# A gated decoder layer on eight cores: phase 1 in 256-token tiles, in steps of two channel chunks

### Which function is being tuned?

```python
D_MODEL, SEQ, P_DIM, LRU_C = 1024, 2048, 256, 8.0   # x: (16, 2048, 1024) f32; IN_COLS = 5120
def rg_lru(x, w_a, b_a, w_x, b_x, lam):              # 8 heads of 128 channels
    r = sigmoid(block_diag_linear(x, w_a, b_a))
    i = sigmoid(block_diag_linear(x, w_x, b_x))
    log_a = -LRU_C * r * softplus(-lam)
    a, mult = exp(log_a), sqrt(-expm1(2.0 * log_a))
    u = mult * (i * x)
    return linear_recurrence(a, u)                   # h[t] = a[t] * h[t-1] + u[t], an associative scan
def reference(x, p, ...):
    h = rmsnorm(x, norm_g)
    xa, ga, xb, gb, ma, mb = split(h @ w_in, [1024, 2048, 2560, 3072, 4096])
    xa = causal_depthwise_conv(xa, conv_w, conv_b)   # 4 taps
    ya = rg_lru(xa, ...) * silu(ga)
    yb = multiscale_pool(xb, pool_w, pool_scale) * silu(gb)   # causal means of 2, 4, 8, 16, then 4 group products
    merged = sigmoid(ma) * (ya @ w_proj_lru) + sigmoid(mb) * (yb @ w_proj_pool)
    x = x + merged @ w_out
    x = x + sigmoid(rmsnorm(x, ple_norm_g) @ w_ple_gate) * (p @ w_ple_proj)
    return rmsnorm(x, final_g)
```

### What was edited?

Phase 1 takes 16 tiles of 256 tokens, each in four steps of two channel chunks (64 steps, 6 more to drain). One step runs the front of step q, the `ga` projection, the recurrence and `ya` of step q-2 and the merge of step q-6. Matmuls have 256 columns instead of 128, and a bank holds two chunks. Eight PSUM banks go round in phase 1; the transposes' banks and six others belong to phase 2. The host hands over a transposed x, a transposed p, and weights in blocks; the normalised h is made on VectorE from the transposed x and the reciprocal root, which goes through memory to be spread over partitions, and TensorE's transposes of h and p are gone. Weights are loaded in pairs of chunks in the order of use. `exp(2z)` is now the square of `exp(z)`, and the scale of z goes into ScalarE's Exp. `w_out` has its own place and is loaded before phase 1 ends. Phase 2's arithmetic is as before.

```diff
-T = 128
+T = 256
+NQ = 4 * NT
+MLAG = 6
+GLAG = 2
+LAST = NQ + MLAG
+NB1, NB2 = 8, 6
...
+def ring1():
+    place = {}
+    for q in range(LAST):
+        names = []
+        if q < NQ: names.append(("xa", q))
+        if 0 <= q - GLAG < NQ: names.append(("ga", q - GLAG))
+        if 0 <= q - MLAG < NQ: names.append(("ma", q - MLAG))
+        if q < NQ: names.append(("cv", q))
+        if 0 <= q - MLAG < NQ: names.append(("mb", q - MLAG))
+        if q < NQ: names.append(("xb", q // 2) if q % 2 == 0 else ("gb", q // 2))
+        if q % 2 == 0 and 0 <= q // 2 - 1 < NQ // 2: names.append(("pw", q // 2 - 1))
+        if q < NQ: names += [("r", q), ("i", q)]
+        if 0 <= q - MLAG < NQ: names += [("pl", q - MLAG), ("pp", q - MLAG)]
+        for name in names: place[name] = len(place)
...
 GpSimd: loads of phase 1
+                def load_f(blk, s):
+                    e.dma_start(out=w_f[:, blk:blk + 2], in_=w_in_d[blk:blk + 2].rearrange("b p k n -> p b k n")).then_inc(s, 16)
+                load_f(XA, d_xa[0])
+                load_f(XB, d_xb[0])
...
+                for i in range(4):
+                    for half, s in ((0, d_ma), (8, d_mb)):
...
 TensorE: the order of a step
+                        project("xa", q, w_f, XA + 2 * s, hT[j % 3], 8)
+                        project("ga", p, w_f, GA + 2 * (p % 4), hT[p // 4 % 3], 8)
+                        project("ma", n, w_m, 2 * (n % 4), hT[n // 4 % 3], 8)
...
+                        e.wait_ge(a_xs, q + 1)
+                        for c in range(2):
+                            for tap in range(4):
+                                ins = e.matmul(bank[:, c, :], lhsT=dg[:, tap, 2 * s + c, :], rhs=xs[q % 3][:, c, tap:tap + T],
...
+                        project("mb", n, w_m, 8 + 2 * (n % 4), hT[n // 4 % 3], 8)
+                        project("xb", q // 2, w_f, XB + 2 * (q // 2 % 2), hT[j % 3], 8)
+                        project("gb", q // 2, w_f, GB + 2 * (q // 2 % 2), hT[j % 3], 8)
...
+                        e.wait_ge(a_xcb, q + 1)
...
+                        project("pl", n, w_pl, 2 * (n % 4), ya[jm % 2], 8)
+                        project("pp", n, w_pp, 2 * (n % 4), yb[jm % 2], 4)
 ScalarE, in a step
+                    if q % 2 == 0 and q >= 2 and q <= NQ:
+                        for i in (q - 2, q - 1):
+                            e.wait_ge(p_cl, i + 1)
+                            e.activation(out=flat(be[i % 3]), in_=flat(be[i % 3]), func=AF.Sqrt, scale=-1.0,
...
+                            e.activation(out=ba[q % 3][:, c, :], in_=ba[q % 3][:, c, :], func=AF.Exp,
+                                         scale=col(CH + 2 * s + c), bias=col(CH + 2 * s + c)).then_inc(a_a, 1)
...
+                        e.activation(out=flat(be[q % 3]), in_=flat(ba[q % 3]), func=AF.Square).then_inc(a_e2, 1)
 VectorE
+                        e.scalar_tensor_tensor(out=hT[j % 3][:, 2 * i + c, :], in0=xT[k % 3][:, c, :],
+                                               scalar=col(G1 + 2 * i + c), in1=rbc[j % 2][:], op0=ALU.mult,
...
+                            e.tensor_tensor_scan(out=be[p % 3][:, c, :], data0=ba[p % 3][:, c, :], data1=bx[p % 3][:, c, :],
```

More of the change, by code:

```diff
@@ L26 @@
[L26 to L50, removed]
@@ L53, in build_program @@
-def build_program(debug=False):
+NB1, NB2 = 8, 6
+XA, GA, XB, GB = 0, 8, 16, 20
+CW, CB, BA, BX, LAM, PSC, G1 = 0, 32, 40, 48, 56, 64, 68
+NCST = 76
+HBA, HBX, HPSC, CH, MH, TMP = 76, 84, 92, 96, 104, 105
+def ring1():
+    place = {}
+    for q in range(LAST):
+        names = []
+        if q < NQ:
+            names.append(("xa", q))
+        if 0 <= q - GLAG < NQ:
+            names.append(("ga", q - GLAG))
+        if 0 <= q - MLAG < NQ:
+            names.append(("ma", q - MLAG))
+        if q < NQ:
+            names.append(("cv", q))
+        if 0 <= q - MLAG < NQ:
+            names.append(("mb", q - MLAG))
+        if q < NQ:
+            names.append(("xb", q // 2) if q % 2 == 0 else ("gb", q // 2))
+        if q % 2 == 0 and 0 <= q // 2 - 1 < NQ // 2:
+            names.append(("pw", q // 2 - 1))
+        if q < NQ:
+            names += [("r", q), ("i", q)]
+        if 0 <= q - MLAG < NQ:
+            names += [("pl", q - MLAG), ("pp", q - MLAG)]
+        for name in names:
+            place[name] = len(place)
+    return place
@@ L54, in build_program, with ring2 @@
+def ring2():
+    place = {}
+    for t in range(NU + 2):
+        if t < NU:
+            place["d0", t] = len(place)
+            place["d1", t] = len(place)
+        if t >= 2:
+            for name in ("g0", "e0", "g1", "e1"):
+                place[name, t - 2] = len(place)
+    return place
+def build_program():
     nc = bass.Bass("TRN2", target_bir_lowering=False)
@@ L62, in build_program @@
[L62 to L68, removed]
@@ new lines, in build_program @@
+        stat2 = sb("stat2", [128, 4, NU], F32)
+        w_m = sb("w_m_sb", [128, 16, 8, 128], BF16)
+        w_pl = sb("w_pl_sb", [128, 8, 8, 128], BF16)
+        w_pp = sb("w_pp_sb", [128, 8, 4, 128], BF16)
+        hT = [sb("hT%d" % i, [128, 8, T], BF16) for i in range(3)]
+        ya = [sb("ya%d" % i, [128, 8, T], BF16) for i in range(2)]
+        yb = [sb("yb%d" % i, [128, 4, T], BF16) for i in range(2)]
+        tha = sb("tha", [128, 2, T], F32)
+        thb = sb("thb", [128, 2, T], F32)
+        mT = [sb("mT%d" % i, [128, 2, T], BF16) for i in range(2)]
@@ L122, in build_program @@
             carry = sb1("carry", [128, NSEQ, 8], F32)
[L123 to L127, removed]
+            bank1 = [ps1("ps%d" % i, [128, 2, T], F32) for i in range(NB1)]
         with ExitStack() as s2:
             sb2 = lambda name, shape, dty: s2.enter_context(nc.sbuf_tensor(name, shape, dty))
+            ps2 = lambda name, shape, dty: s2.enter_context(nc.psum_tensor(name, shape, dty))
             w_out = sb2("w_out_sb", [128, 8, D], BF16)
@@ L141, in build_program @@
[L141 to L158, removed]
@@ L166, in build_program @@
[L166 to L172 removed]
+            x1nT = [sb2("x1nT%d" % i, [128, 8, U], BF16) for i in range(3)]
@@ new lines, in build_program @@
+            pT = [sb2("pT%d" % i, [128, 2, U], BF16) for i in range(3)]
+            bank2 = [ps2("qs%d" % i, [128, 512], F32) for i in range(NB2)]
+            tp = [ps2("tp%d" % i, [128, 8, U], BF16) for i in range(2)]
+        full1 = sems("ps_full", NB1)
+        full2 = sems("qs_full", NB2)
+        d_cst, d_xin, d_rst = sem("d_cst"), sem("d_xin"), sem("d_rst")
+        d_xa, d_ga, d_xb, d_gb = sems("d_xa", 4), sems("d_ga", 4), sems("d_xb", 2), sems("d_gb", 2)
+        d_wa, d_wx, d_pw = sem("d_wa"), sem("d_wx"), sem("d_pw")
@@ new lines, in build_program @@
+        d_xr, d_mi, d_pT, d_y = sems("d_xr", 5), sems("d_mi", 3), sems("d_pT", 3), sems("d_y", 5)
+        v_x1, a_s2, p_r2, v_n2, pe_t2, a_t2 = [sem(n) for n in "v_x1 a_s2 p_r2 v_n2 pe_t2 a_t2".split()]
+        a_th, v_th, v_x2, a_s3, p_r3, v_y = [sem(n) for n in "a_th v_th v_x2 a_s3 p_r3 v_y".split()]
+        use1, use2 = ring1(), ring2()
+        emptied1 = {}
+        for q in range(NQ):
+            emptied1["xa", q] = a_xs, q + 1
+            emptied1["ga", q] = v_tg, q + 1
+            emptied1["cv", q] = a_xc, 2 * q + 2
+            emptied1["r", q] = a_thr, 2 * q + 2
+            emptied1["i", q] = a_thi, 2 * q + 2
+            emptied1["ma", q] = a_tm, 2 * q + 1
+            emptied1["mb", q] = a_tm, 2 * q + 2
+            emptied1["pl", q] = v_ma, q + 1
+            emptied1["pp", q] = v_mb, q + 1
@@ new lines, in build_program @@
+        for g in range(NQ // 2):
+            emptied1["xb", g] = a_xb, g + 1
+            emptied1["gb", g] = v_sg, g + 1
+            emptied1["pw", g] = v_yb, 2 * g + 2
+        by_place1 = {n: name for name, n in use1.items()}
+        emptied2 = {}
+        for t in range(NU):
+            for h in range(2):
+                emptied2["d%d" % h, t] = v_x1, 2 * t + h + 1
+                emptied2["g%d" % h, t] = a_th, 2 * t + h + 1
+                emptied2["e%d" % h, t] = v_th, 2 * t + h + 1
@@ new lines, in build_program, with filled1, claim1, filled2 @@
+        by_place2 = {n: name for name, n in use2.items()}
+        def filled1(e, what, i):
+            u = use1[what, i]
+            e.wait_ge(full1[u % NB1], u // NB1 + 1)
+            return bank1[u % NB1]
+        def claim1(e, what, i):
+            u = use1[what, i]
+            if u >= NB1:
+                s, n = emptied1[by_place1[u - NB1]]
+                e.wait_ge(s, n)
+            return bank1[u % NB1], full1[u % NB1]
+        def filled2(e, what, t):
+            u = use2[what, t]
+            e.wait_ge(full2[u % NB2], u // NB2 + 1)
+            return bank2[u % NB2]
@@ L174, in col, with emptied_by_phase1, claim2 @@
+        def emptied_by_phase1(e, b):
+            s, n = emptied1[by_place1[max(u for u in by_place1 if u % NB1 == b)]]
+            e.wait_ge(s, n)
+        def claim2(e, what, t):
+            u = use2[what, t]
+            if u >= NB2:
```

(259 more changed lines are left out.)

954 lines of the change are left out of this document (385 added, 569 removed).

### What did one profiled run look like?

One profiled execution on the slowest core, in us unless ns is written; L12 is line 12 of the kernel. 1 busy time (PEld: TensorE's weight loads), 2 busy tenths in 40 slices (PEclk: granted clock), 3 DMA queues, 4 the chain that ended last, 5 costly groups with the idle time before them and its releaser, 6 DMA issues.

```text
span 1383.2 us, 42888 instructions; the slowest of 8 cores (1372.3 to 1383.2 us)
## 1 busy us (share of the span) xinstructions
PE 1155.4 (84%) x16704; PEld 1000.1 (72%) x16704; DVE 830.1 (60%) x1428; ACT 801.5 (58%) x1636; POOL 268.7 (19%) x698
## 2 busy tenths in 40 slices
PE   2311999899999899999899999899997399999995
PEld 2311998899998899999899998898997244444442
DVE  0031566666666565666666666666665257777776
ACT  0022676567776567777667776656775145555554
POOL 5000112111212111211111221211211012222221
PEclk9555999999999999999999999999999799999998
DMA  9999400001000001000001000001000734544451
GB/s 135 136 163 126 79 26 25 25 31 43 25 25 25 25 25 48 26 25 26 25 25 48 25 25 25 26 25 42 31 10 9 268 124 168 181 170 169 175 186 77
DMA packets 56520, 99.41 MB, mean 72 GB/s; under 512 B 16896, under 2 KB 31232, under 8 KB 56064
## 3 DMA queue, kind: packets, MB, share of 16 engines
q1 hardware_dynamic: 39392, 77.65, 17.4%
q0 software_dynamic: 16928, 19.01, 10.6%
HBM read 90.48 MB, written 29.88 MB: 87 GB/s over the span
## 4 chain that ended last, share of the span: by engine, by line
PE 31%; DVE 27%; ACT 13%; issue 13%; SPq 4%; DMA 4%; POOL 4%; another core or an unknown queue 2%; DVEq 1%; ACTq 1%; POOLq 0%
PE ps L422 9%; DVE e L740 7%; PE ps L468 6%; PE ps L483 6%; ACT thr L595 5%; PE ps L430 4%; SPq L226 4%; DVE yaT L748 3%; DVE za L768 3%; DMA cst<-ple_norm_g 3%; DVE xc L733 3%; ACT e L606 2%; ACT thi L600 2%; ACT hb L514 2%
## 5 line engine op out<-in xcount | busy, mean ns | idle before, releaser
L378 PE MATMUL ps<-hT,w_in_sb 128*128 128x128 bf16 x10240 | 596.4, 221 | 38.4 <-DMA w_in_sb<-w_in 17.2
L378 PEld LDWEIGHTS ps<-hT,w_in_sb 128*128 128x128 bf16 x10240 | 582.8, 99 | 48.0 <-issue 48.0
L422 PE MATMUL ps<-yaT,w_pl_sb 128*128 128x128 bf16 x2048 | 128.0, 222 | 64.5 <-DVE yaT L748 64.5
L422 PEld LDWEIGHTS ps<-yaT,w_pl_sb 128*128 128x128 bf16 x2048 | 119.3, 99 | 69.1 <-issue 69.0
L523 ACT ACTIVATE hT<-tp 128x1024 bf16<-128x1024 bf16 x32 | 32.8, 1024 | 230.2 <-PE tp L368 230.2
L350 POOL TENSOR_SCALAR e<-e 128x1024 f32<-128x1024 f32 x32 | 52.1, 1627 | 468.0 <-ACT e L606 468.0
L468 PE MATMUL ps<-w_out_sb,mIn 128*128 128x512 bf16 x512 | 119.7, 389 | 21.3 <-DMA mIn<-m_scr 21.3
L483 PE MATMUL ps<-w_pg_sb,x1nT 128*128 128x512 bf16 x512 | 120.9, 379 | 3.2 <-ACT pT L629 3.2
L347 POOL COPY carry<-e 128x1 f32<-128x1 f32 x256 | 56.7, 221 | 262.2 <-DVE e L740 239.6
L468 PEld LDWEIGHTS ps<-w_out_sb,mIn 128*128 128x128 bf16 x512 | 49.7, 100 | 77.8 <-issue 27.1
L740 DVE TENSOR_TENSOR_SCAN e<-za,carry,xc 128x128 f32<-128x128 f32 x256 | 99.7, 462 | 7.6 <-DVE xc L733 7.6
(11 more groups left out here) (98 smaller groups left out, 1714.4 us busy)
## 6 DMA issues: line engine op xcount, KB each, us to landing
xin<-x SPq DMA_DIRECT2D x32, 512.0 KB, 4.1
xr<-x SPq DMA_DIRECT2D x32, 512.0 KB, 3.6
y<-xr SPq DMA_DIRECT2D x32, 512.0 KB, 2.9
w_in_sb<-w_in POOLq DMA_DIRECT2D x10, 1024.0 KB, 47.3
m_scr<-mT SPq DMA_DIRECT2D x32, 256.0 KB, 2.2
mIn<-m_scr SPq DMA_DIRECT2D x32, 256.0 KB, 3.9
pin<-p SPq DMA_DIRECT2D x32, 128.0 KB, 3.8
w_pl_sb<-w_proj_lru POOLq DMA_DIRECT2D x1, 2048.0 KB, 109.2
```

The lines of the kernel that those rows point to most:

```text
L378: ins = e.matmul(bank[:, q * 128:(q + 1) * 128], lhsT=w_in[:, k, col0 + q * 128:col0 + (q + 1) * 128], rhs=hT[j % 2][:, k, :], start=(k == ...
L422: ins = e.matmul(bank[:, q * 128:(q + 1) * 128], lhsT=w_pl[:, k, o * 128:(o + 1) * 128], rhs=yaT[b][:, k, :], start=(k == 0), stop=(k == 7))
```

### How fast was the old version?

| | before |
|---|---|
| time, median of 3 (lowest, highest) | 1385.65 us (1384.67, 1385.79) |
| the profiled execution's own time | 1384.74 us |
| its span, slowest core (fastest core) | 1383.2 us (1372.3) |
| busy: TensorE, VectorE, ScalarE, GpSimd | 1155.4, 830.1, 801.5, 268.7 us |
| granted TensorE clock, mean | 0.949 |
| DMA: moved, by GpSimd's cast queue | 99.41 MB, 19.01 MB |
| chain that ended last: TensorE, VectorE, ScalarE, issue | 31%, 27%, 13%, 13% |

### Faster or slower?

Slower: a run takes 5.0% more time than it did.

The kernel after takes 1455.89 us (median), the kernel before beside it 1385.16 us: a ratio of 1.0504, 95% interval [1.0482, 1.0525]. The change makes the kernel slower by 5%; 1195 us had been forecast. The profiled execution took 1452.86 us, with a span of 1451.3 us. In some executions the cores of one die ran at a lower granted clock (one of the four of the kernel after, 1544 us); ratios and intervals leave these out, medians do not.

What follows compares the result with a forecast made beforehand. Phase 1 was taken as bound by TensorE at its steady pace. Head 50, tiles 830, new waits 35, turn 5, phase 2 280 and tail 10 sum to 1210 us, taken as 1195, range 1140 to 1260.

Steps and rivals of the forecast that it cites:

- the term for new waits: Phase 1: new, smaller waits from ScalarE's and VectorE's work and PSUM bank turnover, 0.5 us a step, 35 us.
- the 50 us charged for the head: Start of the kernel: 50 us charged against a dense TensorE while first weights load, some at a low clock.
- A matmul of 256 columns at no more than twice the 56.4 ns of one of 128, and so 52 us a tile: Phase 1: 468 matmuls per 256 tokens take about 52 us, where two tiles took 58.6; 16 tiles make 830 us.
- Phase 2 in 280 us and a tail of 10: Phase 2: loses 64 transposes of p, keeps its matmuls, so 280 us of 310, then a tail of 10 us.
- The row of 310 us: Phase 2 before the change: profile stretch of 310 us with 276.04 busy, from which the 280 us was taken.
- The waits for the scratch at the turn to phase 2: Between phases 1 and 2: waits for the scratch shrink from 21.3 us to about 5.
- the step from the sum of 1210 to 1195: Whole kernel: forecast set at 1195 us instead of the summed 1210, as twice 56.4 ns is an upper bound.
- The named way to be slower: Phase 1: in-order convolution-ScalarE-gate chain with table loads holds TensorE 4 us in each of 64 steps, about 1420 us; slower 0.04.

### Why was the prediction wrong?

The forecast was 1195 us, the kernel took 1455.9 us. **The cause is one thing that the sum had no term for: the way through memory that the norm's reciprocal root takes.** To spread the root over partitions, the kernel writes 1 KB per tile in 256 pieces of 4 bytes and reads it back, and VectorE, then TensorE, wait for it. With that way left out, and with it h's whole wait for its root, the kernel took 1254.2 us, 202 us less; with the way and its waits kept but written as two pieces of 512 bytes, 1286.8 us. So 169 of the 202 us belong to the form of the write.

- **The step that failed** is the term for new waits, "0.5 us a step, 35 us", and the 50 us charged for the head: neither has anything for the root's way. The chain of the new h was never followed: load x, squares on ScalarE, root on GpSimd, write, read, product on VectorE. The new waits were found by going through the engines' busy time and the PSUM banks, and a latency between engines shows in neither. In the kernel's code it could be seen: a DMA marked `allow_slow_non_contiguous`, whose landing SyncE waits for, and a VectorE program in which the product for the next tile stands ahead of the recurrence.
- **Where the 202 us lay** (198.6 between the two profiled spans). In the head, the kernel after does 426 matmuls in its first 200 us, the one without the way 957. The remaining matmuls up to phase 2 take 135.7 ns each (958.1 us for 7062) against 116.6 (761.2 us for 6531). So 531 x 116.6 ns = 62 us are lost in the head and 7062 x 19.1 ns = 135 us behind it.
- **The clock takes a share of that.** In a stretch of the even pace, the kernel after has a granted clock of 0.94 and TensorE is busy 115.5 ns per matmul (252.97 us for 2190); without the way it is 1.00 and 109.8 ns. So 5.7 of the 19.1 ns are the clock. Its levels are 2.4 and 1.2 GHz, and here it falls when TensorE has worked and then stands: from 164 us on TensorE stood, the granted clock of the next 8 us was 0.61, and of the 40 us after that 0.50. (Before its first product the rows show 1.00.) A wait of 7.9 us at the even pace thus cost more than its length: 16 matmuls behind it took 3.18 us, where 16 others of the same product took 1.91 (start, length, what, and in brackets the wait before it):

```profile
510.81 1.91 PE L474 MATMUL ps<-ya,w_pl_sb 128*128 128x256 bf16 x16
...
531.75 3.18 PE L474 MATMUL ps<-ya,w_pl_sb 128*128 128x256 bf16 x16 [7.89 <-DVE thg L839]
```

- **A matmul of 256 columns at no more than twice the 56.4 ns of one of 128, and so 52 us a tile,** was right, once the root's way is left out: 109.8 ns, and 53.4 us a tile with its waits, where the forecast had 54 with them. (468 matmuls of 112.8 ns are 52.8 us, so 16 tiles would have been 845 us by that bound, not 830; the rounding did no harm.) So the wider matmuls, the lag of six steps and the eight banks do what was expected of them.
- **Phase 2 in 280 us and a tail of 10** came out: 293 us. But this was luck in part. The row of 310 us that it was worked out from starts 32 us before the first product with `w_out`. From that product on the kernel before took 291 us, so the transposes of p that went have gained nothing there.
- **The waits for the scratch at the turn to phase 2** were to shrink from 21.3 to about 5 us and did not: they are 19.2 us, and 18.2 without the root's way.
- **The 50 us lost in the head** were too little even without the root's way. That kernel's first 200 us hold 957 matmuls, 109 us at the even pace of 114.1 ns, so 91 us are lost. Of the 59 us that separate 1254 from 1195, 41 are this, and 15 are the step from the sum of 1210 to 1195, which had been taken off because twice 56.4 ns is an upper bound.
- **The named way to be slower** (ScalarE's chain with its table loads, 1420 us) came near the time, but that was chance: the cause is another. With the square root, and so every one of its 64 table loads, left out, the kernel took 1457.9 us, so none of them is on the path. And with the root's way left out and that chain kept whole, a tile takes 53.4 us.

What the two remedies do differs by stage. With the whole chain of the root one tile earlier, and the slow write as it was, the kernel took 1373.0 us and a tile 56.4 us instead of 64.1: at the even pace it is nearly enough to start early, since a way of 20 to 30 us is hidden in a tile of 55. In the head it is not: that run did 451 matmuls in 200 us, hardly more than 426. My reading is that the first tiles have nothing to hide the way behind. There the write's form counts twice, since while the small pieces are under way the weights hardly move either. Of the kernel after, the stretch from 94 to 106 us, within its second write (busy us of each engine with counts, then clock, DMA share, GB/s):

```profile
94.00:106.00 12.00, 8.01 (x71) 6.49 (x68) 0.60 (x1) 11.37 (x21) 0.94 (x3) 1.00 0.71 9
```

The DMA engines are 71% busy and move 9 GB/s, while weights are still to come; the 34 us before moved 183 GB/s, and in the same 12 us the kernel without the way moved 200. In its first 60 us the kernel after moved 7.09 MB, with the write in two pieces 10.29 MB, without it 10.65 MB.

The 33 us between 1286.8 and 1254.2 us lie in the head, where VectorE still waits three times for the root, 78.7 us in all. The longest of these waits, 43.8 us, is for the third write, which takes 45 us even in two pieces. Meanwhile the casts of weights take 93.6% of the DMA engines' time, the last of them those of `w_out` and `w_ple_gate`, which only phase 2 needs, and the load of x just ahead in the queue takes 38.4 us. That these casts hold it is read from the trace; no run moved them. Open is also why the 256-piece write makes the read behind it slower.

### What carries over to other kernels?

When a change moves a value from one engine's layout to another's through memory, follow that value from its first input to its first reader and price the way as a latency, from rows, before adding up busy time: here 1 KB in each of 16 tiles cost 202 us. Count the pieces of such a DMA, not its bytes, and start it a whole tile ahead: fewer pieces gained 169 us here, the earlier start 83. In an in-order program, look at what stands behind each new wait: VectorE's wait for the next tile's factor held back a bank that the present tile needed.

### What did the runs show of the hardware?

A write of 1 KB to memory in 256 pieces of 4 bytes took 8.9 to 16.8 us in three tiles of the even pace, with the DMA engines 19% busy; the same 1 KB in 2 pieces of 512 bytes took 3.2 us in the same place. And it slows others: 9 GB/s for all queues together over 12 us in which one such write was under way, with the engines counted as 71% busy, against 200 GB/s in the same 12 us of the kernel without it. The Trainium skill, in "DMA: Bandwidth & Descriptors", section "Specifications", says that a piece under 512 bytes is done as read, change and write back; these times agree with a high price per piece, but no run here shows that mechanism.

In the kernel without the root's way, the granted clock was 1.00 on all eight cores over 300 us with 2628 or 2629 matmuls each, 109.8 ns for 256 columns.
